# Seven ring slots for eight, and one more hgrn weight unit kept on chip

## The chip, the cores and the metric

One core of one Trainium2 chip. The metric is the time of one launch in device microseconds, median of several runs; lower is better.

## What is computed

A trunk of two layers over 256 positions of width 1024. Layer 0 mixes tokens by sliding-window attention, layer 1 by HGRN2, a gated recurrence. After each mixer comes a PEER block: every position picks 16 of 16384 one-neuron experts for each of 8 heads by product keys.

```
def peer_ffn(xn, w_q, sub_keys, u_tab, v_tab):
...
        expert = i1 * PEER_N_KEYS + i2
        gates = jax.nn.softmax(cv, axis=-1)
        u = u_tab[expert]
        act = jax.nn.gelu(jnp.einsum('pd,phkd->phk', xb, u).astype(jnp.float32), approximate=False)
        return jnp.einsum('phk,phkd->pd', (gates * act).astype(xb.dtype), v_tab[expert])
```

For 256 positions, 2 layers and 128 experts each, the rows u and v (1024 floats each) have to be fetched: 65,536 pairs of 8 KB. Everything is float32.

HGRN2 multiplies the normed input by `w_in` (1024 x 4096) before its recurrence, and its result by `w_out` (1024 x 1024):

```
def hgrn2(xn, w_in, lower_bound, out_gain, w_out):
...
    q, f, i, g = jnp.split(xn @ w_in, 4, axis=-1)
```

## The kernel before

The 256 positions are two tiles of 128 partitions. The main loop has `PHASES` = 4 phases (a layer and a tile each: layer 0 tile 0, layer 0 tile 1, layer 1 tile 0, layer 1 tile 1) of `PER` = 128 slots. Slot q of phase p handles row n = 128p + q, which is one expert for every position of the tile: a gather of 128 x 8 KB = 1 MB.

**The foreground, a row.** GpSimd issues the indirect DMA (L552) into one of `RING` = 8 places of `ring`, 8 KB per partition each. VectorE multiplies the u half by the input and sums (L1135, "the dot"); ScalarE makes the coefficient (L683 gelu, L572 coef) and scales an identity by it (L572 diag); TensorE adds diag times the v half into `acc` (L1545) and so frees the ring place (`slots_free`). 69 of the 512 rows go by VectorE at the end instead (L1144, `v_added`). GpSimd's gather n waits for the row whose place it takes, n - 8, and every 16th also for the routing of its head (`r_done`). Places are given by `slot_of(n)` = (n + 5) % RING, so the first three gathers go into places 5, 6 and 7.

**Places 0 to 4 at the start.** Until the attention projections of the second tile are done, ring places 0 to 4 hold attention's input weights (9216 words per partition, four and a half places). They are read in the order of `ahead(g)` (L1274), and the first gathers into places 0 to 4 wait for `a_proj` to reach 5, 6, 6, 7, 7 (`ring_groups`).

**Beside the rows** each slot of a phase carries a piece of other work at fixed slot numbers: the routing of the next heads (L1495, L1517 and VectorE's top-k), and the token mixer of the *other* tile: attention for tile 1 in phase 0, hgrn for tile 0 in phase 1, hgrn for tile 1 in phase 2. Phase 3 has only routing.

**hgrn's input weights.** `w_in` is cut into 16 units of 1 MB; a tile needs all 16, so with both tiles there are 32 uses, x = 0 to 31 (`project`, L1417 and L1420). Use x reads place `UNIT_PLACE[x]`: 0, 1, 2 are the three homes in `wmix` (whose first contents are attention's output weights), 3 to 6 lie in parts of `wroute` that are free for a while. `UNIT_KEPT` says which uses of the second tile find their unit still on chip from the first; the others are loaded again. SyncE's loads stand in one queue in the order of `UNIT_LOADS` (phase: slot: use) and the other loads of that loop. A slot number there only orders the queue; when a load starts is set by its wait, in `load_unit` (L453) on the out-projection of attention for the first three uses, else on `h_proj` of the last use of the place, or on `r_score`. A waiting load holds up all behind it. Other loads of the queue are the routing weights (L472, 2304 KB each) and hgrn's output weights (L461, 1 MB each).

Of the kernel before, what the change touches and what calls it, by code (L numbers as in the profile page):

```python
# [14 lines left out]
P = 128  # L15
TILES = 2
D = 1024
# [3 lines left out]
ITERS = 4  # L21
# [14 lines left out]
EXPERTS = KEYS * KEYS  # L36
RH = 2
RHC = RH * 2
RING = 8
DIAGS = 4  # L40
PER = PH * TOPK
PHASES = 4
# [6 lines left out]
MIXED = 105  # L49
UNITS = 5  # L50
UNIT_HOMES = 3
UNIT_PLACES = 7
PAIR_ORDER = ((0, 1, 2, 3), (0, 1, 2, 3), (0, 1, 3, 2), (0, 1, 3, 2))
CHUNKS = 6
FIRST_CHUNK = (0, 2, 3, 4, 5)
# [60 lines left out]
def vector_row(n):  # L116
    return n % PER in VECTOR_ROWS[n // PER]


def vector_rows(n):  # L120
    return sum(vector_row(m) for m in range(n))
# [6 lines left out]
def heads_at(tile, i):  # L128
    return i if tile == 0 else (3, 2, 0, 1)[i]
# [6 lines left out]
def unit_part(x):  # L136
    return x % 4 // 2, x % 2


UNIT_PLACE = (0, 1, 2, 0, 1, 2, 0, 1, 5, 6, 2, 0, 3, 4, 1, 0,  # L140
              3, 4, 1, 0, 5, 6, 2, 1, 0, 2, 1, 0, 2, 1, 0, 2)
UNIT_KEPT = {16: 12, 17: 13, 18: 14, 19: 15, 20: 8, 21: 9, 22: 10}
UNIT_LOADS = {0: {40: 0, 61: 1, 82: 2},
              1: {12: 3, 15: 4, 19: 5, 22: 6, 32: 7, 33: 8, 34: 9, 35: 10, 39: 11, 59: 12, 60: 13, 62: 14, 63: 15},
              2: {19: 23, 22: 24, 39: 25, 42: 26, 52: 27, 56: 28, 59: 29, 62: 30, 72: 31}}


def unit_load(x):
    return UNIT_KEPT.get(x, x)


def loads_into_place(load):
    return sum(UNIT_PLACE[m] == UNIT_PLACE[load] for m in range(load + 1) if m not in UNIT_KEPT)


def last_use_of_place(load):
    return max(m for m in range(load) if UNIT_PLACE[m] == UNIT_PLACE[load])

# [10 lines left out]
def trunk(nc, x, cos, sin, masks_attn, masks_hgrn, ident_in, place_in, gains, mixer_gain, sinks, lb_raw, out_gain,  # L169
          attn_in, attn_out, hgrn_in, hgrn_out, route_w, experts, out):  # L170
    with ExitStack() as ctx:
        def sb(name, shape, dtype=F32):
            return ctx.enter_context(nc.sbuf_tensor(name, shape, dtype))
# [4 lines left out]
        def sem(name):  # L178
            return ctx.enter_context(nc.semaphore(name))

        ring = sb("ring", [P, RING * 2 * D])
        wmix = sb("wmix", [P, UNIT_HOMES + 1, 2 * D])
        wroute = sb("wroute", [P, ITERS, (KT + 1) * RHC * P])
        h = sb("h", [P, TILES, D])
# [6 lines left out]
        place = sb("place", [P, 2, TOPK], U32)  # L191
# [147 lines left out]
        wout0_in = [sem(f"wout0_in{g}") for g in range(ITERS)]  # L339
        whgrn_in = [sem(f"whgrn_in{k}") for k in range(UNIT_PLACES)]  # L340
        whgrn_out_in = sem("whgrn_out_in")
        wroute_in = [sem(f"wroute_in{k}") for k in range(ITERS)]
        slot_in = [sem(f"slot_in{k}") for k in range(RING)]
        out_done = sem("out_done")
# [16 lines left out]
        a_outproj = sem("a_outproj")  # L361
# [20 lines left out]
        def unit_weights(place):  # L382
            if place < UNIT_HOMES:
                return wmix[:, place]
            pair, at_ = ITERS - 1 - (place - UNIT_HOMES) // 2, (place - UNIT_HOMES) % 2
            return wroute[:, pair, at_ * 2 * D:(at_ + 1) * 2 * D]

        def slot_of(n):
            return (n + 5) % RING

        def ring_groups(k):
            return (1, 2, 2, 3, 3)[k]
# [50 lines left out]
        def _(sp):  # L443
            def load_unit(x):
                place, (j, half) = UNIT_PLACE[x], unit_part(x)
                tile, i = x // 16, x // 4 % ITERS
                if x < UNIT_HOMES:
                    sp.wait_ge(a_outproj, ITERS + 1 + x)
                elif place < UNIT_HOMES:
                    sp.wait_ge(h_proj, last_use_of_place(x) + 1)  # L450
                else:
                    sp.wait_ge(r_score, CHUNKS + (6 if place < UNIT_HOMES + 2 else 5))
                sp.dma_start(unit_weights(place), hgrn_in[heads_at(tile, i) * 2 + j][:, half * 2 * D:(half + 1) * 2 * D]).then_inc(whgrn_in[place], 16)  # L453
# [9 lines left out]
            def load_route(layer, pair):  # L463
                if layer and pair < 2:
                    sp.wait_ge(r_score, CHUNKS + 3 + pair)
                elif layer:
                    sp.wait_ge(h_proj, 18 if pair == 3 else 22)
                elif pair == ITERS - 1:
                    sp.wait_ge(a_outproj, ITERS)
                elif pair == 2:  # L470
                    sp.wait_ge(a_proj, 2 * ITERS)
                sp.dma_start(wroute[:, pair], route_w[layer * ITERS + pair]).then_inc(wroute_in[pair], 16)  # L472
# [30 lines left out]
            for p in range(PHASES):  # L503
                for q in range(PER):
                    if p == 0 and q == LAST_AHEAD[-1] + 1:
                        load_route(0, 2)
                    elif p == 1 and q == 4:
                        load_route(1, 0)
                    elif p == 1 and q == 104:
                        load_route(1, 1)  # L510
                    elif p == 2 and q == 15:
                        load_route(1, 3)
                    elif p == 2 and q == 36:
                        load_route(1, 2)
                    if q in UNIT_LOADS.get(p, {}):
                        load_unit(UNIT_LOADS[p][q])
                    if p == 0:
                        if q == 103:
                            load_hgrn_out(0, 0)
                    elif p < 3:  # L520
                        hgrn_loads(p, q)
                    if p == 3 and q == 5:
                        sp.wait_ge(norm_done, norm_at(3, 0) + 1)
                        sp.dma_start(out[0], xn[:, 0]).then_inc(out_done, 16)
# [5 lines left out]
        def _(pool):  # L530
# [5 lines left out]
            for n in range(PHASES * PER):  # L536
# [5 lines left out]
                elif n % TOPK == 0:  # L542
                    pool.wait_ge(r_done, n // TOPK + 1)
                if n < RING and k < 5:
                    pool.wait_ge(a_proj, ITERS + ring_groups(k))
                if n >= RING and vector_row(n - RING):
                    pool.wait_ge(v_added, vector_rows(n - RING) + 1)
                elif n >= RING:
# [716 lines left out]
        def _(pe):  # L1265
# [130 lines left out]
            def project(n, r):  # L1396
# [6 lines left out]
                for u in range(2):  # L1403
                    x = 4 * n + r // 7 * 2 + u
                    load, half = unit_load(x), unit_part(x)[1]
                    place = UNIT_PLACE[x]
                    w = unit_weights(place).rearrange("p (k c) -> p k c", k=KT // 2)
# [328 lines left out]
```

## Time and profile before

| | us |
|---|---|
| median of 3 runs (1483.34 to 1484.56) | 1483.97 |
| the profiled execution, its own time | 1483.46 |
| its span, first to last instruction | 1481.7 |
| TensorE busy | 1289.1 (87%) |
| VectorE busy | 1075.9 (73%) |
| ScalarE busy | 612.0 (41%) |
| GpSimd busy | 603.0 (41%) |
| bytes moved by DMA | 603.44 MB, mean 407 GB/s |

TensorE's mean granted clock is 0.967 of full speed. The page shows the 16 DMA engines' busy share in 40 slices of 37 us; a share of 1.01 in a window is a rounding of full. Which places of the program are full and which have holes is read from the windows below. A row of a timeline gives start and length, then engine, line, operation and names, and in brackets how long the engine stood idle before it and what ended that. SPq and GpSimd's DMA rows are the issuing of a transfer, not the transfer; "us to landing" is the time from the start of the issue until all 16 engines have reported their share.

### The profile page before, as it was taken

Reading aid. Unit: us, or ns where it says so; the run is one execution under the profiler, and the core shown is the slowest. Engines: PE = TensorE matmul, PEld = TensorE weight load, DVE = VectorE, ACT = ScalarE, POOL = GpSimd, SP = SyncE. Lnnn points to the kernel's source line nnn. Section 1 sums busy time; section 2 is a strip of 40 time slices with the busy share of each in tenths; the row PEclk is TensorE's granted clock in tenths of the full one; section 3 lists DMA queues with packets and bytes.
Section 4 is the critical chain, followed back from the end, with each engine's and each line's share of the span. In section 5 each row is a group of like instructions: output and inputs, shape, how many; then the busy total and the mean of one; then the engine's idle time right before and its main releaser. Section 6 shows DMA issues by size and latency. Waiting matters only on the chain.

```text
span 1481.7 us, 15275 instructions
## 1 busy us (share of the span) xinstructions
PE 1289.1 (87%) x4728; PEld 712.4 (48%) x4728; DVE 1075.9 (73%) x2659; ACT 612.0 (41%) x1826; POOL 603.0 (41%) x521
## 2 busy tenths in 40 slices
PE   8998987978888999798997799978999789877777
PEld 5664544434545657464454465745545344422222
DVE  3578887865787788796589778788759877675444
ACT  3344344343443343343455335234445443443334
POOL 0144455543444234333445434433444454434442
PEclk9999999999999999999999999999999899999999
DMA  9499999999999999999999999999999999999996
GB/s 371 178 403 421 421 420 422 421 421 421 422 420 421 411 419 402 421 422 422 421 420 421 422 398 401 421 422 420 413 421 421 415 421 421 421 421 421 422 422 268
DMA packets 83393, 603.44 MB, mean 407 GB/s; under 512 B 9904, under 2 KB 10608, under 8 KB 12016
## 3 DMA queue, kind: packets, MB, share of 16 engines
q0 software_dynamic: 74016, 536.90, 87.6%
q1 hardware_dynamic: 8576, 65.05, 10.7%
q8 instruction: 37, 0.61, 0.2%
q10 hardware_dynamic: 720, 0.52, 0.1%
q14 instruction: 44, 0.36, 0.1%
HBM read 601.39 MB, written 1.05 MB: 407 GB/s over the span
## 4 chain that ended last, share of the span: by engine, by line
DMA 45%; PE 32%; DVE 13%; ACT 8%; issue 2%; POOL 0%; DVEq 0%; POOLq 0%; ACTq 0%
DMA ring<-experts,idx 44%; PE acc L1545 19%; DVE ring L1135 7%; PE rbank L1495 3%; ACT diag L572 2%; PE ab L1417 1%; PE acc L1274 1%; ACT L683 1%; ACT coef L572 1%; PE ab L1420 1%; PE y L1285 1%; ACT gel L683 1%; DMA ring<-attn_in 1%; ACT L678 1%; DVE h L1144 1%
## 5 line engine op out<-in xcount | busy, mean ns | idle before, releaser
L1545 PE MATMUL acc<-ring,diag 128*128 128x512 f32 x1772 | 881.6, 625 | 175.2 <-ACT diag L572 163.7
L552 POOL DMA_INDIRECT ring<-experts,idx x510 | 596.7, 1170 | 801.1 <-PE acc L1545 672.3
L1135 DVE CUSTOM_DVE_ANT_0 ring<-ring,xn 128x1024 f32<-128x1024 f32 x512 | 624.3, 1221 | 279.3 <-DMA ring<-experts,idx 276.2
L1545 PEld LDWEIGHTS acc<-ring,diag 128*128 128x128 f32 x1772 | 317.9, 195 | 558.5 <-ACT diag L572 302.2
L683 ACT ACTIVATE gel<-dots 128x1 f32<-128x1 f32 x512 | 103.6, 202 | 746.0 <-DVE dots L1135 745.2
L572 ACT ACTIVATE diag<-ident,coef 128x128 f32<-128x128 f32 x443 | 178.0, 402 | 14.5
L572 ACT ACTIVATE coef<-gate,gel 128x1 f32<-128x1 f32 x512 | 150.9, 295 | 26.6 <-DVE h L1144 10.2
L1495 PEld LDWEIGHTS rbank<-xTs,wroute 128*128 128x128 f32 x832 | 113.3, 195 | 54.3 <-issue 53.3
L1495 PE MATMUL rbank<-xTs,wroute 128*128 128x128 f32 x832 | 114.7, 279 | 0.3 <-issue 0.3
L1144 DVE SCALAR_TENSOR_TENSOR h<-ring,coef,h 128x1024 f32<-128x1024 f32 x69 | 88.4, 1282 | 4.5 <-ACT coef L572 4.5
L1417 PEld LDWEIGHTS ab<-xTs,wmix 128*128 128x128 f32 x384 | 51.0, 195 | 12.8 <-issue 12.1
L1417 PE MATMUL ab<-xTs,wmix 128*128 128x128 f32 x384 | 52.3, 277 | 0.0
L1420 PE MATMUL ab<-wmix,xTs 128*128 128x256 f32 x192 | 51.0, 387 | 0.0
L683 ACT ACT_TABLE_LOAD x35 | 44.9, 1283 | 0.6
L1135 DVE DVE_READ_ACCUMULATOR2_ANT dots<- 128x1 f32 x512 | 42.1, 82 | 0.0
L1420 PEld LDWEIGHTS ab<-wmix,xTs 128*128 128x128 f32 x192 | 34.7, 195 | 10.8 <-issue 8.2
L1473 PE MATMUL y<-wmix,xn 128*128 128x512 f32 x64 | 32.7, 592 | 0.0
L678 ACT ACT_TABLE_LOAD x19 | 24.4, 1283 | 0.3
L1433 PEld LDWEIGHTS cbank<-mix 128*128 128x128 f32 x128 | 18.9, 196 | 10.1 <-issue 10.1
L1433 PEld LDWEIGHTS ab<-mix 128*128 128x128 f32 x128 | 18.4, 196 | 8.5 <-issue 8.0
L535 POOL MEMSET xn<- 128x256 f32 x1 | 0.3, 312 | 54.4 <-PE acc L1269 54.4
L915 DVE TENSOR_TENSOR mix<-mix 128x256 f32<-128x256 f32 x48 | 20.4, 425 | 1.7
(290 smaller groups left out, 1021.6 us busy)
## 6 DMA issues: line engine op xcount, KB each, us to landing
wmix<-hgrn_in SPq DMA_DIRECT2D x21, 1024.0 KB, 9.3
wroute<-route_w SPq DMA_DIRECT2D x8, 2304.0 KB, 13.0
ring<-experts,idx POOLq DMA_INDIRECT x510, 15.1
wmix<-hgrn_out SPq DMA_DIRECT2D x7, 1024.0 KB, 9.5
wmix<-attn_out SPq DMA_DIRECT2D x4, 1024.0 KB, 10.8
wroute<-hgrn_in SPq DMA_DIRECT2D x4, 1024.0 KB, 14.1
ring<-attn_in SPq DMA_DIRECT2D x2, 1536.0 KB, 9.1
ring<-attn_in SPq DMA_DIRECT2D x2, 768.0 KB, 8.1
```

Source lines behind the costliest of these rows:

```text
L552: pool.indirect_dma_start(out=ring[:, k * 2 * D:(k + 1) * 2 * D], out_offset=None, in_=experts, in_offset=bass.IndirectOffsetOnAxis(ap=idx ...
L572: return act.activation(to, of, ACT.Copy, scale=scale)
L678: act.activation(ge[:, hs], cvs[:, hs], ACT.Exp, scale=rroute[:, tile:tile + 1]).then_inc(g_exp, 1)
L683: link(act.activation(gel[:, k:k + 1], dots[:, k:k + 1], ACT.Gelu))
L1135: dve.tensor_tensor_reduce(out=u_rows(k), in0=u_rows(k), in1=xn[:, tile], scale=1.0, scalar=0.0, op0=ALU.mult, op1=ALU.add, accum_out=dots ...
L1144: dve.scalar_tensor_tensor(h[:, tile], v_rows(k), coef[:, c:c + 1], h[:, tile], ALU.mult, ALU.add).then_inc(v_added, 1)
L1417: last = nc.tensor.matmul(ab[:, j, c * P:(c + 1) * P], w[:, k, c * P:(c + 1) * P], xTs[:, 0, key], start=first, stop=end, skip_group_check ...
L1420: last = nc.tensor.matmul(ab[:, j, 2 * P:4 * P], xTs[:, 0, key], w[:, k, 2 * P:4 * P], start=first, stop=end, skip_group_check=True)
L1433: last = nc.tensor.matmul((cbank[:], ab[:, 1])[level % 2][:, own], keys, queries, start=True, stop=True)
L1473: last = nc.tensor.matmul(y[:, j * HALF:(j + 1) * HALF], h_oT(tile)[:, c], wmix[:, UNIT_HOMES, c * D + j * HALF:c * D + (j + 1) * HALF], s ...
L1495: last = nc.tensor.matmul(bank_of(u, c), weights_of(u)[:, (k * RHC + c) * P:(k * RHC + c + 1) * P], xTs[:, 1, k], start=k == 0, stop=k == ...
L1545: last = nc.tensor.matmul(acc[:, j * HALF:(j + 1) * HALF], diag[:, m % DIAGS], v_rows(k)[:, j * HALF:(j + 1) * HALF], start=n % PER == 0, ...
```

## The change

The ring gets seven places; its eighth, 8 KB per partition, becomes `kept_unit`, unit place 7. Use 0 is loaded there, without a wait, and stays until use 24 (the same unit, for the second tile), whose load disappears. Use 3, which now finds place 0 free, is loaded in phase 0 in use 0's stead; use 27 no longer has to wait for use 24, only for use 19.

```
-RING = 8
+RING = 7
...
-UNIT_PLACES = 7
+UNIT_PLACES = 8
...
-UNIT_PLACE = (0, 1, 2, 0, 1, 2, 0, 1, 5, 6, 2, 0, 3, 4, 1, 0,
-              3, 4, 1, 0, 5, 6, 2, 1, 0, 2, 1, 0, 2, 1, 0, 2)
-UNIT_KEPT = {16: 12, 17: 13, 18: 14, 19: 15, 20: 8, 21: 9, 22: 10}
-UNIT_LOADS = {0: {40: 0, 61: 1, 82: 2},
-              1: {12: 3, 15: 4, 19: 5, 22: 6, 32: 7, 33: 8, 34: 9, 35: 10, 39: 11, 59: 12, 60: 13, 62: 14, 63: 15},
-              2: {19: 23, 22: 24, 39: 25, 42: 26, 52: 27, 56: 28, 59: 29, 62: 30, 72: 31}}
+UNIT_PLACE = (7, 1, 2, 0, 1, 2, 0, 1, 5, 6, 2, 0, 3, 4, 1, 0,
+              3, 4, 1, 0, 5, 6, 2, 1, 7, 2, 1, 0, 2, 1, 0, 2)
+UNIT_KEPT = {16: 12, 17: 13, 18: 14, 19: 15, 20: 8, 21: 9, 22: 10, 24: 0}
+UNIT_LOADS = {0: {30: 0, 40: 3, 61: 1, 82: 2},
+              1: {15: 4, 19: 5, 22: 6, 32: 7, 33: 8, 34: 9, 35: 10, 39: 11, 59: 12, 60: 13, 62: 14, 63: 15},
+              2: {19: 23, 39: 25, 42: 26, 52: 27, 56: 28, 59: 29, 62: 30, 72: 31}}
...
+        kept_unit = sb("kept_unit", [P, 2 * D])
...
+            if place == UNIT_PLACES - 1:
+                return kept_unit[:]
...
-                if x < UNIT_HOMES:
-                    sp.wait_ge(a_outproj, ITERS + 1 + x)
+                if x == 0:
+                    pass
+                elif x <= UNIT_HOMES:
+                    sp.wait_ge(a_outproj, ITERS + 1 + x % UNIT_HOMES)
```

TensorE, VectorE and ScalarE keep their instructions in the same order. What moves is on the two queues that start transfers.

SyncE's queue from the last routing weights of layer 0 to the first hgrn loads of phase 1, before ("waits" names the semaphore; the first row waits for attention's projections):

```order
L472 DMA wroute<-route_w 128x4608 [waits a_outproj]
L472 DMA wroute<-route_w 128x4608 [waits a_proj]
L453 DMA wmix<-hgrn_in 128x2048 [waits a_outproj] x3
L461 DMA wmix<-hgrn_out 128x2048 [waits a_outproj]
L472 DMA wroute<-route_w 128x4608 [waits r_score]
L453 DMA wmix<-hgrn_in 128x2048 [waits h_proj] x5
```

and of the change:

```order
L477 DMA wroute<-route_w 128x4608 [waits a_outproj]
L477 DMA wroute<-route_w 128x4608 [waits a_proj]
L458 DMA kept_unit<-hgrn_in 128x2048
L458 DMA wmix<-hgrn_in 128x2048 [waits a_outproj] x3
L466 DMA wmix<-hgrn_out 128x2048 [waits a_outproj]
L477 DMA wroute<-route_w 128x4608 [waits r_score]
L458 DMA wmix<-hgrn_in 128x2048 [waits h_proj] x4
```

Phase 0 has one unit load more, right behind the routing weights, and phase 1 one less.

The same queue in phase 2, from the second-last routing weights of layer 1, before:

```order
L472 DMA wroute<-route_w 128x4608 [waits h_proj]
L453 DMA wmix<-hgrn_in 128x2048 [waits h_proj] x2
L472 DMA wroute<-route_w 128x4608 [waits h_proj]
L453 DMA wmix<-hgrn_in 128x2048 [waits h_proj] x2
L461 DMA wmix<-hgrn_out 128x2048 [waits h_outproj]
```

and of the change:

```order
L477 DMA wroute<-route_w 128x4608 [waits h_proj]
L458 DMA wmix<-hgrn_in 128x2048 [waits h_proj]
L477 DMA wroute<-route_w 128x4608 [waits h_proj]
L458 DMA wmix<-hgrn_in 128x2048 [waits h_proj] x2
L466 DMA wmix<-hgrn_out 128x2048 [waits h_outproj]
```

One of the two loads ahead of the last routing weights is gone (use 24).

GpSimd's gathers from the first, before:

```order
L552 DMA ring<-experts,idx 128x2048 [waits first_eight_done]
L552 DMA ring<-experts,idx 128x2048 x2
L552 DMA ring<-experts,idx 128x2048 [waits a_proj] x5
L552 DMA ring<-experts,idx 128x2048 [waits slots_free,r_done]
L552 DMA ring<-experts,idx 128x2048 [waits v_added]
```

and of the change:

```order
L557 DMA ring<-experts,idx 128x2048 [waits first_eight_done]
L557 DMA ring<-experts,idx 128x2048
L557 DMA ring<-experts,idx 128x2048 [waits a_proj] x5
L557 DMA ring<-experts,idx 128x2048 [waits slots_free]
L557 DMA ring<-experts,idx 128x2048 [waits v_added,r_done]
```

Two gathers start without a free place to wait for, not three, and the waits on `a_proj` begin one gather earlier.

## Rows read from the trace of the kernel before

**Rows 1.** The page: busy time of the engines, and the gathers' DMA queue.

```profile
PE 1289.1 (87%) x4728; PEld 712.4 (48%) x4728; DVE 1075.9 (73%) x2659; ACT 612.0 (41%) x1826; POOL 603.0 (41%) x521
...
q0 software_dynamic: 74016, 536.90, 87.6%
```

**Rows 2.** Windows: length, busy PE, PEld, DVE, ACT, POOL; clock, DMA share, GB/s.

```profile
110.00:480.00 370.00, 317.79 (x1123) 170.41 (x1122) 285.29 (x707) 157.10 (x478) 170.42 (x142) 0.94 1.01 421
...
505.00:520.00 15.00, 15.00 (x87) 11.21 (x86) 10.16 (x28) 4.19 (x13) 3.99 (x4) 1.00 0.98 390
...
585.00:592.00 7.00, 7.00 (x46) 5.84 (x45) 6.83 (x15) 2.33 (x11) 4.62 (x4) 1.00 0.92 334
...
855.00:880.00 25.00, 25.00 (x130) 17.28 (x131) 18.61 (x45) 9.52 (x30) 10.11 (x8) 0.94 1.01 420
880.00:897.00 17.00, 17.00 (x81) 11.79 (x81) 14.46 (x50) 5.12 (x19) 4.70 (x5) 1.00 0.90 332
...
1055.00:1466.00 411.00, 346.66 (x987) 156.30 (x987) 275.12 (x636) 172.50 (x523) 182.92 (x164) 0.98 1.01 420
```

**Rows 3.** Timeline of VectorE near the end: the dots of rows 507 and 508.

```profile
1463.66 1.23 DVE L1135 CUSTOM_DVE_ANT_0 ring<-ring,xn 128x1024 f32<-128x1024 f32 x1 [1.25 <-DMA ring<-experts,idx]
...
1466.14 1.23 DVE L1135 CUSTOM_DVE_ANT_0 ring<-ring,xn 128x1024 f32<-128x1024 f32 x1 [1.24 <-DMA ring<-experts,idx]
```

**Rows 4.** Timeline of GpSimd: issues of gathers 0, 3, 4 and 6.

```profile
68.93 1.08 POOL L552 DMA_INDIRECT ring<-experts,idx  x1 [12.46 <-DVE idx L1006]
...
73.21 0.94 POOL L552 DMA_INDIRECT ring<-experts,idx  x1 [0.71 <-PE acc L1274]
78.37 1.17 POOL L552 DMA_INDIRECT ring<-experts,idx  x1 [4.22 <-PE acc L1274]
...
83.53 0.94 POOL L552 DMA_INDIRECT ring<-experts,idx  x1 [1.85 <-PE rbank L1274]
```

**Rows 5.** Timeline of TensorE: the projections `ahead(0)` and `ahead(1)`, then `ahead(2)`.

```profile
67.51 10.59 PE L1274 MATMUL acc<-ring,xTs 128*128 128x384 f32 x32
77.94 5.32 PE L1274 MATMUL rbank<-ring,xTs 128*128 128x384 f32 x16
```

**Rows 6.** DMA issues in 68.8 to 69.2 us: gather 0, us to landing.

```profile
ring<-experts,idx POOLq DMA_INDIRECT x1, 5.7
```

**Rows 7.** Timeline of VectorE: the dots of rows 2 and 13.

```profile
79.65 1.23 DVE L1135 CUSTOM_DVE_ANT_0 ring<-ring,xn 128x1024 f32<-128x1024 f32 x1 [0.91 <-DMA ring<-experts,idx]
...
115.93 1.23 DVE L1135 CUSTOM_DVE_ANT_0 ring<-ring,xn 128x1024 f32<-128x1024 f32 x1 [3.23 <-DMA ring<-experts,idx]
```

**Rows 8.** Timeline of SyncE's queue: routing weights, uses 3 to 7, uses 23 and 24.

```profile
24.01 79.65 SPq L472 DMA_DIRECT2D wroute<-route_w  x3
...
451.96 66.55 SPq L453 DMA_DIRECT2D wmix<-hgrn_in  x5
...
835.71 17.39 SPq L453 DMA_DIRECT2D wmix<-hgrn_in  x2
```

**Rows 9.** DMA issues in 852.7 to 852.9 us: the load of use 24, us to landing.

```profile
wmix<-hgrn_in SPq DMA_DIRECT2D x1, 1024.0 KB, 9.0
```

**Rows 10.** Timeline of TensorE and VectorE: rows 278 and 279, and row 281's dot.

```profile
854.87 5.32 PE L1545 MATMUL acc<-ring,diag 128*128 128x512 f32 x8 [2.13 <-ACT diag L572]
...
862.54 1.22 DVE L1135 CUSTOM_DVE_ANT_0 ring<-ring,xn 128x1024 f32<-128x1024 f32 x1 [2.19 <-DMA ring<-experts,idx]
```

**Rows 11.** Timeline of GpSimd: issues of gathers 295, 296, 297 and 298.

```profile
890.05 0.94 POOL L552 DMA_INDIRECT ring<-experts,idx  x1 [3.22 <-PE acc L1545]
892.66 0.94 POOL L552 DMA_INDIRECT ring<-experts,idx  x1 [1.67 <-PE acc L1545]
895.47 0.94 POOL L552 DMA_INDIRECT ring<-experts,idx  x1 [1.86 <-PE acc L1545]
898.94 1.01 POOL L552 DMA_INDIRECT ring<-experts,idx  x1 [2.53 <-PE acc L1545]
```

**Rows 12.** DMA issues in 892.5 to 892.9 us: gather 296, us to landing.

```profile
ring<-experts,idx POOLq DMA_INDIRECT x1, 8.1
```

## The prediction

> **What bounds the kernel now.** I read the page first. TensorE is the busiest engine, 87% of the span, and the gathers' queue alone takes 87.6% of 16 DMA engines' time [rows 1]. So I asked the windows which of the two is full at each stage. From 110 to 480 us and from 1055 to 1466 us the DMA share is 1.01 at 420 to 421 GB/s, while TensorE works 318 of 370 and 347 of 411 us: there the transfers are the bound [rows 2]. The timeline agrees: two dots in succession each waited some 1.25 us for their gather and are 1466.14 - 1463.66 = 2.48 us apart, the pace of 1 MB [rows 3]. Three of the windows have holes in the DMA, 505 to 520 (390 GB/s), 585 to 592 (334) and 880 to 897 (332), and in each of the three TensorE is busy for the whole window. From 855 to 897 us TensorE does not pause at all, 25.00 of 25 and 17.00 of 17 us [rows 2]. In such a spell TensorE is the bound, and what carries the DMA over it is the ring: transfers run ahead only as far as places are free.
>
> So there are two kinds of stretch. In the full ones a megabyte less is 2.48 us less, and the DMA must be kept fed. In TensorE's spells a megabyte less buys nothing, and each place less makes the hole longer. The start is a third case: the places are still occupied there.
>
> **The sum goes against** the profiled execution's own time of 1483.46 us; the median of the runs is 1483.97, 0.5 more, and I add the change to that. A measurement of this kernel can tell about 0.2%, 3.0 us, from no change; even the whole megabyte, 2.48 us, is under that.
>
> **Use 24's load disappears: 0 us of gain.** Its issue is over at 835.71 + 17.39 = 853.1 us, and it lands 9.0 us after that began, near 861.8 [rows 8, 9]. TensorE's unbroken spell begins at 854.87, after a last wait of 2.13 us [rows 10], so the megabyte is moved almost wholly under the spell. Without it the gathers come 2.48 us earlier, reach the end of the ring earlier, and the hole of 880 to 897 (10% of 17 us, 1.7 us, averaged over the engines) grows by as much. Bounds: 0, if TensorE has all it needs from 854.87 on; a gain of 2.48, if the spell could begin earlier. For the second speaks one row: VectorE stood 2.19 us for row 281's gather, at 862.54, inside the spell [rows 10]; TensorE had other work meanwhile. I take 0, by the windows.
>
> **Use 3's load moves from phase 1 to phase 0, and use 0's ahead of it: 0 us.** Before, uses 3 to 7 are issued from 451.96 us; now use 3 takes use 0's old turn, and use 0 goes right behind the last routing weights of layer 0, whose issue ends the group at 24.01 + 79.65 = 103.66 us [rows 8]. Between there and 452 us every row is 2.48 us later than it would be, and from then on it is not. What covers this is that the DMA is full on either side [rows 2]; were the cover gone (a hole at 452 to 500 us that it now fills), it would cost up to 2.48. Nothing is queued behind use 0 that could start sooner, as use 3 waits for attention. Use 27 starts right behind the output weights rather than some slots later, in a full stretch again: 0. It passes no load in the queue. The one new instruction less on SyncE's queue is not on any path.
>
> **The start: +2.0 us.** Gather 3 was issued at 73.21, after `ahead(0)`; gather 4 at 78.37, when `ahead(1)` was through, half of the 10.59 us from 67.51 being 72.8 and the whole 78.1; gather 6 at 83.53, after `ahead(2)` [rows 4, 5]. With seven places each of these waits belongs to a gather one earlier: gather 3 is issued at 78.37, gather 5 at 83.53. Gather 0 took 5.7 us from issue to landing with nothing before it [rows 6], so 5.7 is the least a gather takes. Gather 2 landed just before its dot at 79.65, for which VectorE waited [rows 7]; in a full queue gather 3 lands at 79.6 + 2.5 = 82.1. Now it can't before 78.37 + 5.7 = 84.1: 2.0 us later. The next ones follow at their pace: gather 4 is issued right behind gather 3, some 1.3 us later, gather 5 at 83.53, and each has one or two transfers ahead of it by then. VectorE and TensorE are behind their gathers in these first rows, but at row 13 the dot waits 3.23 us for its gather again [rows 7], and the DMA is full from there. So the 2.0 us are late DMA that nothing gives back. Bounds: 0, if it were made up before row 13; 5.16, the whole shift of the issue. I take the worked value.
>
> The Trainium skill has a shorter latency (*DMA: Bandwidth & Descriptors*, "Anatomy of one DMA — SWDGE (gpsimd) path": about 2.0 us and then the bytes at 436 GB/s), which is 4.4 us for 1 MB. By that page gather 3 would land at 82.8, the start would cost 0.7 us instead of 2.0, and the sum below would be 1.2 to 1.3 us less. The trace does not agree: 5.7 us [rows 6].
>
> **The spell of 855 to 897: +0.5 us.** In the spell GpSimd issues a gather whenever TensorE frees a place: 890.05, 892.66, 895.47, 898.94 [rows 11]. With seven places a gather waits for the row after the one it waited for, so gather 295 gets 296's issue time, 296 gets 297's, and 297 gets 298's, all moved by the 2.0 us of the start. Relative to those 2.0 us: gather 296 landed at 892.66 + 8.1 = 900.8 [rows 12], so 295, one pace ahead, at 898.3. Now 295 can at 892.66 + 5.7 = 898.4, 0.1 later, and 296 at 895.47 + 5.7 = 901.2, 0.4 later. Then the routing weights of 2304 KB are in the queue and feed the DMA beside gather 297. Bounds: 0.1, and 2.8, if the 8.1 us of [rows 12] are what a gather takes there whatever is ahead of it (895.47 + 8.1 - 900.8). With fewer gathers in front I take the value nearest 5.7, 0.5.
>
> **Elsewhere: 0.** In the full stretches a gather has 7 others before it; with 6 the DMA is still full. A ring place less also cuts how far GpSimd runs ahead of `r_done`, which makes that wait shorter. TensorE's and VectorE's instructions are the same.
>
> **Sum:** +2.0 + 0.5 + 0 = +2.5 us. 1483.46 becomes 1486.0, and the median 1486.5 us.
>
> **The rivals.**
>
> *The megabyte is banked.* If TensorE's spell starts earlier when its rows do, the 2.48 us come back: 2.0 - 2.5 = -0.5, so 1483.5 us; with the start hidden as well 1481.5. For it: the 2.13 us wait right before the spell and the 2.19 us in it [rows 10]. Against it: two windows with no pause, and a hole in the DMA behind them [rows 2]. The chance is 0.18.
>
> *The ring runs dry: slower.* A gather with few others before it takes 8.1 us, not 5.7, because one of the 16 engines is behind the others and the landing waits for it. Then the spell costs 2.8 instead of 0.5. The two other windows where TensorE is full and the DMA has a hole [rows 2] would cost too; as an estimate a quarter of that each, 0.7, since their holes are shorter, 1.4 together. The sum is 2.0 + 2.8 + 1.4 = 6.2, so 1490.2 us. It decides from the point where a gather issued one TensorE turn (2.6 to 3.5 us here [rows 11]) later finds fewer than 8.1 us to its due landing. For it: [rows 12]. Against it: 8.1 is three transfers at 2.48 and little else, so most of it is queue. A rule speaks for this side: the Trainium skill (*Perfetto Trace Analysis*, "Optimization Strategy") reads the same gap repeating on the engine that should be full as too few buffers. The trace has such gaps in three short windows only [rows 2]. The chance is 0.22.
>
> *The start costs nothing and nothing else changes,* or one copy of a unit is loaded after all, so that the load saved isn't: 1484 us. The order shows one unit less on the queue and a place that no other use takes. The chance is 0.05.
>
> **How the numbers follow.** The forecast has 0.55, with 1485.3 to 1488 as its own range: the start between 1.5 and 2.5, the spell between 0.1 and 2. About two fifths of that lies over 1483.97 + 3.0 = 1486.9. So slower: 0.21 + 0.22 = 0.43. Faster by over 3.0 us needs more than the whole megabyte; I leave 0.03 of the first rival for what I don't see. The same: 0.34 + 0.15 + 0.05 = 0.54. The range reaches from just under the first rival to a little over the second: 1483.2 to 1491.0.
>
> **What would show it.** In the new profile gather 3 is issued near 78.4 and gather 4 near 79.7, and gathers land 2 us later from row 3 on, about 4.5 later between 120 and 452 us, and 2 later again from there to 850. SyncE issues one load of an hgrn input unit less. The bytes fall by 1.05 MB. The window of 880 to 900 shows a lower DMA share than 0.90, with TensorE still at full. From 920 on all stands some 2.5 us later than before, to the end, and the full stretches keep 420 GB/s. The forecast is wrong if the shift at 850 is not about 2 us (the start), if it becomes smaller between 850 and 920 (the megabyte is banked), or if it grows by 2 or more in one of the windows with holes (the ring runs dry).

## The result, and the profile after

| | before | after |
|---|---|---|
| median of 9 runs each, us | 1483.92 | 1487.50 |
| lowest and highest, us | 1483.34, 1484.56 | 1485.96, 1490.02 |
| the profiled execution: its time, its span, us | 1483.46, 1481.7 | 1485.96, 1484.2 |
| bytes moved | 603.44 MB | 602.39 MB |

The ratio of after to before is 1.0025, with a 95% interval of 1.0017 to 1.0033: 3.6 us slower. The profiled execution is the fastest of its nine and shows 2.5 of the 3.6; the rows below explain those 2.5, and the medians of the experiments the whole.

First the page of after, the lines of [rows 1] and its loads of hgrn's input weights:

```profile
PE 1288.4 (87%) x4728; PEld 711.6 (48%) x4728; DVE 1076.6 (73%) x2659; ACT 611.5 (41%) x1826; POOL 596.4 (40%) x521
...
q0 software_dynamic: 74016, 536.90, 87.6%
...
wmix<-hgrn_in SPq DMA_DIRECT2D x19, 1024.0 KB, 9.6
...
ring<-experts,idx POOLq DMA_INDIRECT x510, 12.6
```

The work is the same, and a megabyte less is moved: the load into `kept_unit` and these 19 stand for 21 before. What changed is the last line: a gather takes 12.6 us from issue to landing where it took 15.1. The difference, 2.5 us, is one pace (the time between two landings in a full stretch): with a place less, each gather is issued that much later. The transfer itself isn't faster.

The windows of after (columns as in [rows 2]):

```profile
70.00:85.00 15.00, 15.00 (x48) 8.61 (x47) 10.24 (x39) 6.31 (x14) 5.66 (x7) 1.00 0.85 303
85.00:106.00 21.00, 20.75 (x99) 13.52 (x98) 16.47 (x52) 7.41 (x23) 7.41 (x7) 1.00 0.99 396
...
110.00:480.00 370.00, 313.84 (x1105) 167.76 (x1104) 282.24 (x702) 155.78 (x474) 166.62 (x140) 0.93 1.01 418
505.00:520.00 15.00, 15.00 (x85) 11.02 (x85) 10.57 (x25) 5.09 (x16) 4.49 (x4) 1.00 1.01 419
585.00:592.00 7.00, 7.00 (x47) 5.92 (x46) 6.86 (x14) 2.59 (x12) 4.45 (x3) 1.00 0.85 316
855.00:880.00 25.00, 21.93 (x113) 14.72 (x113) 20.39 (x45) 9.10 (x30) 10.57 (x9) 1.00 1.01 420
880.00:897.00 17.00, 17.00 (x87) 12.11 (x86) 12.64 (x42) 5.09 (x16) 4.68 (x5) 1.00 0.87 330
1055.00:1466.00 411.00, 347.15 (x988) 156.80 (x986) 274.78 (x636) 172.17 (x522) 182.83 (x166) 0.98 1.01 420
```

and the same two windows at the start in before:

```profile
70.00:85.00 15.00, 15.00 (x48) 8.61 (x47) 10.15 (x39) 6.36 (x14) 7.00 (x8) 1.00 0.93 348
85.00:106.00 21.00, 20.75 (x99) 13.53 (x99) 16.47 (x52) 7.41 (x23) 7.38 (x7) 1.00 1.01 412
```

The full stretches keep their 418 to 420 GB/s. The start loses twice: (348 - 303) x 15 us = 0.68 MB up to 85 us, and (412 - 396) x 21 = 0.34 MB from there to 106, under a TensorE that is busy in both. The prediction priced only the first. GpSimd at the start (answers to [rows 4]), then the dots of rows 2, 12 and 13 (to [rows 7]) and of row 508 (to [rows 3], 2.5 us later):

```profile
73.26 0.94 POOL L557 DMA_INDIRECT ring<-experts,idx  x1 [1.96 <-PE acc L1279]
78.42 1.67 POOL L557 DMA_INDIRECT ring<-experts,idx  x1 [4.22 <-PE acc L1279]
80.39 0.94 POOL L557 DMA_INDIRECT ring<-experts,idx  x1 [0.30 <-issue]
83.58 0.94 POOL L557 DMA_INDIRECT ring<-experts,idx  x1 [2.24 <-PE rbank L1279]
...
102.33 1.34 POOL L557 DMA_INDIRECT ring<-experts,idx  x1 [2.96 <-PE acc L1550]
```

```profile
80.78 1.23 DVE L1140 CUSTOM_DVE_ANT_0 ring<-ring,xn 128x1024 f32<-128x1024 f32 x1 [1.49 <-DMA ring<-experts,idx]
...
116.57 1.23 DVE L1140 CUSTOM_DVE_ANT_0 ring<-ring,xn 128x1024 f32<-128x1024 f32 x1 [6.16 <-DMA ring<-experts,idx]
...
121.53 1.22 DVE L1140 CUSTOM_DVE_ANT_0 ring<-ring,xn 128x1024 f32<-128x1024 f32 x1 [2.54 <-DMA ring<-experts,idx]
...
1468.61 1.23 DVE L1140 CUSTOM_DVE_ANT_0 ring<-ring,xn 128x1024 f32<-128x1024 f32 x1 [1.25 <-DMA ring<-experts,idx]
```

Gather 3 is issued at 78.42, as forecast. The dots of rows 3 to 11, though, stand at their old times within 0.1 us. It is row 12 that stands out: its dot was at 110.28, and is at 116.57. Before, its gather was issued at 98.39, ahead of the 2304 KB of routing weights on SyncE's queue; now it waits for its place until 102.33, and the routing weights (103.38) and the kept unit (103.75) are moved beside it. Row 13, at 115.93 before, is at 121.53: 5.6 later, some 2.1 of which come with the kept unit's own megabyte (edit 1 below, without that load, has 3.5 at this row).

How much later than before the dots of further rows stand, from the two timelines (the "shift" in what follows): +8.0 at row 48, +5.9 at row 136, +2.3 at row 144 (use 3's load is no longer there), +3.1 at row 272, +2.6 at row 288, +6.0 at row 304 (use 27's load, now early), +2.6 at row 400, +2.5 at row 500.

### The profile page after: what moved, and what is told of

It reads as the page before. It is cut to its first block, busy times and chain, and to the rows that moved or that the text cites. A ratio compares the mean times of both kernels' runs of the same rounds, so it can differ in the third digit from the quotient of the medians.

```text
span 1484.2 us, 15274 instructions
## 1 busy us (share of the span) xinstructions
PE 1288.4 (87%) x4728; PEld 711.6 (48%) x4728; DVE 1076.6 (73%) x2659; ACT 611.5 (41%) x1826; POOL 596.4 (40%) x521
## 2 busy tenths in 40 slices
DMA packets 83249, 602.39 MB, mean 406 GB/s; under 512 B 9888, under 2 KB 10592, under 8 KB 12000
## 3 DMA queue, kind: packets, MB, share of 16 engines
HBM read 600.34 MB, written 1.05 MB: 405 GB/s over the span
## 4 chain that ended last, share of the span: by engine, by line
DMA 40%; PE 36%; DVE 13%; ACT 8%; issue 2%; POOL 1%; POOLq 0%; DVEq 0%; ACTq 0%
DMA ring<-experts,idx 40%; PE acc L1550 21%; DVE ring L1140 7%; PE rbank L1500 3%; PE ab L1422 2%; ACT diag L577 2%; PE ab L1425 1%; ACT L688 1%; PE acc L1279 1%; PE y L1290 1%; ACT coef L577 1%; POOL ring L557 1%; DVE h L1149 1%; ACT gel L688 1%; DMA ring<-attn_in 1%
## 5 line engine op out<-in xcount | busy, mean ns | idle before, releaser
L1422 PEld LDWEIGHTS ab<-xTs,wmix 128*128 128x128 f32 x352 | 47.8, 198 | 12.4 <-issue 11.7
L1422 PE MATMUL ab<-xTs,wmix 128*128 128x128 f32 x352 | 48.9, 281 | 0.0
L1425 PE MATMUL ab<-wmix,xTs 128*128 128x256 f32 x176 | 45.9, 383 | 0.0
L1425 PEld LDWEIGHTS ab<-wmix,xTs 128*128 128x128 f32 x176 | 31.7, 195 | 9.5 <-issue 7.2
## 6 DMA issues: line engine op xcount, KB each, us to landing
ring<-experts,idx POOLq DMA_INDIRECT x510, 12.6
```

Of the source, the lines that this page charges most:

```text
L1422: last = nc.tensor.matmul(ab[:, j, c * P:(c + 1) * P], w[:, k, c * P:(c + 1) * P], xTs[:, 0, key], start=first, stop=end, skip_group_check ...
L1425: last = nc.tensor.matmul(ab[:, j, 2 * P:4 * P], xTs[:, 0, key], w[:, k, 2 * P:4 * P], start=first, stop=end, skip_group_check=True)
```

## The experiments

Each was measured beside the kernel before, on one of three chips; the medians of before there were 1483.60, 1483.46 and 1483.45 us. Each interval reaches 0.0009 to 0.0016 to either side, 1.3 to 2.4 us. So the difference between two of these kernels is uncertain by some 2 us, and where an effect is smaller than that the rows have to carry it. An omission below ("no load for use 24") leaves a load out and computes one unit with other weights: it is there for its time alone.

| kernel | median us | ratio to before, 95% interval |
|---|---|---|
| seven slots, all loads | 1487.45 | 1.0027 [1.0016, 1.0038] |
| eight slots, no load for use 24 | 1481.38 | 0.9982 [0.9973, 0.9991] |
| eight slots, no load for use 25 | 1481.36 | 0.9984 [0.9975, 0.9993] |
| after, three gathers free at the start | 1486.81 | 1.0021 [1.0012, 1.0030] |
| seven slots, no load for use 24 | 1487.64 | 1.0024 [1.0015, 1.0033] |
| eight slots, two gathers free at the start | 1485.64 | 1.0013 [1.0004, 1.0022] |
| after, uses 1 and 25 kept | 1485.10 | 1.0006 [0.9997, 1.0015] |
| the same, three gathers free | 1482.94 | 0.9995 [0.9986, 1.0005] |
| uses 1 and 25 kept, loaded at 27 us | 1483.26 | 0.9997 [0.9988, 1.0006] |
| the same, three gathers free | 1481.79 | 0.9992 [0.9983, 1.0001] |
| six slots, all loads | 1515.72 | 1.0203 [1.0187, 1.0219] |
| after, unedited | 1486.20 | 1.0020 [1.0011, 1.0029] |

**1. Seven slots, all loads.** One line of before:

```
-RING = 8
+RING = 7
```

> The ring alone: seven slots, and every load of hgrn's input weights where the kernel before has it, so all the computation is the reference's. Theory of the prediction (the saved megabyte brings nothing, since it lies ahead of 854.87 us, where TensorE has rows enough; the cost is the third free gather at the start): the same time as the changed kernel, which measured 1.0025 of before, so 1.002 to 1.003 (+2.5 to +4.5 us), and the profiled span within 0.7 us of the changed kernel's 1484.2. Rival (the megabyte is banked, and the changed kernel is the sum of a ring that costs more and a gain of some 2.5 us): about 1.0042 (+6 us), and gathers behind row 289 some 2.5 us later than in the changed kernel.

1.0027: the same as after. So the unit that is kept, with all the loads it moves, shows no gain beside seven slots, within some 2 us. Its shift is +1.9 us at gather 3's landing, +3.5 at the dots of rows 13 to 24, +3.2 at row 280, +2.9 at row 500: all that stays has come by 120 us (between rows 29 and 241 it goes from +1.8 to +5.7, and returns to +3.3). The spell to 897 us adds 1.7 at row 297 and gives it back by row 400.

**2. The megabyte by itself, with eight slots.** Use 24 reads what use 19 left in its place:

```
-UNIT_KEPT = {..., 22: 10}
+UNIT_KEPT = {..., 22: 10, 24: 19}
-              2: {19: 23, 22: 24, 39: 25, ...}
+              2: {19: 23, 39: 25, ...}
```

> Before, with eight slots, and the load for use 24 left out: use 24 reads what use 19 read, so this kernel leaves out that load and computes one unit with other weights. Theory of the prediction: a megabyte less at 835.71 us is worth nothing, since TensorE has rows through the stretch behind it: ratio 1.000, within 0.5 us. Rival (banked): the megabyte's 2.5 us at 420 GB/s move all gathers behind it ahead: ratio 0.9983 (-2.5 us). In the rows the two differ at the dots behind 897 us: unchanged from before, or 2 us and more earlier.

0.9982, 2.2 us less: the prediction's theory fell, and the rival's number came ("the megabyte is banked"). But not by the rival's way. TensorE's spell doesn't start earlier (the dots of rows 285 to 296 are 0.2 us from before's); the gathers under it land 2.2 us earlier, and wait in the ring until 897 us, when the DMA becomes the bound again. The dot of row 298 shows it, of before and then of this kernel:

```profile
913.16 1.23 DVE L1135 CUSTOM_DVE_ANT_0 ring<-ring,xn 128x1024 f32<-128x1024 f32 x1 [1.34 <-DMA ring<-experts,idx]
```

```profile
911.44 1.22 DVE L1135 CUSTOM_DVE_ANT_0 ring<-ring,xn 128x1024 f32<-128x1024 f32 x1
```

**3. A megabyte in a full stretch.** The same edit for use 25, which reads what use 10 read.

> Before, with eight slots, and the load for use 25 (issued at 905.65 us, where the DMA engines are full from 897 us on) left out: use 25 reads the unit of use 10, so this kernel leaves out that load and computes one unit with other weights. Theory: a megabyte less in a stretch without holes moves all the gathers behind it ahead by its 2.5 us, to the end: ratio 0.9983 (-2.5 us). Rival (something other than the DMA engines sets the pace there, or a later hole takes it back): ratio 1.000.

0.9984, 2.2 us less, as expected. Within the intervals, ahead of the spell or behind it, a megabyte is worth the same with eight slots.

**4. The same omission with seven slots.** Edits 1 and 2 together.

> The ring of seven with every load where the kernel before has it, but that of use 24 left out (it reads what use 19 read: one unit is computed with other weights). With eight slots the same omission gave 0.9982 (-2.2 us), against the prediction. New theory (a ring of seven has its slots full by 886 us, since TensorE's spell to 897 us is behind time and the DMA engines have run ahead of it: the megabyte turns into a hole): within 0.8 us of the ring of seven with all loads, ratio 1.0022 to 1.0030. Rival (the megabyte is banked with seven slots too, and what cancels it in the changed kernel is the earlier loads of uses 0, 3 and 27): 2.1 us less than the ring of seven, ratio 1.0013, and the dots behind row 304 about 2 us earlier than in the ring of seven.

1.0024, against 1.0027 with the load: no gain. A gain of 2.2 us as with eight slots would stand just outside the 2.1 us by which this difference is uncertain, so the rows decide. The issue of gather 292 (GpSimd's timeline) and its time to landing (DMA issues) tell why, both first of edit 2, with eight slots, and then of this kernel:

```profile
878.06 0.94 POOL L552 DMA_INDIRECT ring<-experts,idx  x1 [2.85 <-PE acc L1545]
```

```profile
ring<-experts,idx POOLq DMA_INDIRECT x1, 9.6
```

```profile
888.40 0.94 POOL L552 DMA_INDIRECT ring<-experts,idx  x1 [4.17 <-PE acc L1545]
```

```profile
ring<-experts,idx POOLq DMA_INDIRECT x1, 5.4
```

With eight slots it is issued nearly ten microseconds before its landing is due and lands right behind gather 291 (885.2, 887.7). With seven it waits until TensorE has freed its place at 888.40, when gather 291 is all but in (889.5), and lands 4.3 us behind it, at 893.8, where the pace would be 2.5. Against before, this execution's gathers land 4.7 us later at row 278, 2.2 at row 291, when the missing load has gained its 2.5, 4.1 at row 293 and 4.9 at row 295: the gain is gone. (Edit 2's land 0.3 us later at row 278, 2.1 earlier at row 291 and still 2.1 earlier at row 295.) In the window of 880 to 897, seven slots with the load and without it:

```profile
880.00:897.00 17.00, 17.00 (x87) 12.00 (x86) 12.64 (x42) 5.09 (x16) 4.68 (x5) 1.00 0.92 358
```

```profile
880.00:897.00 17.00, 17.00 (x92) 12.25 (x91) 12.41 (x36) 4.81 (x15) 4.20 (x5) 1.00 0.84 316
```

(358 - 316) x 17 us = 0.71 MB of the 1.05 are a hole now. A window stands still while the kernels shift, so a wider one is safer: from 870 to 897 us seven slots go from 381 to 355 GB/s and from 897 to 910 from 417 to 398, 0.95 MB in all. With eight slots the same omission takes (364 - 341) x 27 us = 0.62 MB from 870 to 897 and nothing behind it, and from 910 to 1055 us the DMA rises from 418 to 421 GB/s and makes 0.44 MB of it good.

**5. The start by itself, with eight slots.**

```
-            return (n + 5) % RING
+            return (n + 6) % RING
```

> Before, with eight slots, but rows placed from slot 6 on, so that only two gathers can start before TensorE has finished with attention's weights in the ring; nothing else is changed and all the computation is the reference's. Theory of the prediction (the third free gather's later start is paid in full): +2.0 us, ratio 1.0013, and the dot of row 3 some 2 us later. Theory after the first runs (with three gathers free from the start the seven slots still cost 3 us, so they cost at the fill of the ring behind 100 us and not at the third gather, and TensorE's spell to 115 us hides a later start): ratio 1.0000 to 1.0005.

1.0013, 2.2 us more: the first of the two theories, that of the prediction. Gather 3 is issued at 78.13 and lands 1.9 us later; the dots behind row 13 are 1.1 later, at row 64 1.9, at the end 1.5 (its profiled execution is one of its faster ones).

**6. Three gathers free, with seven slots.** Group 2's input weights are split, five slices of eight in the ring and three in the kept unit's room, so that no weight lies in slots 4 to 6:

```
-            return (n + 5) % RING
+            return (n + 4) % RING
...
-            sp.dma_start(win0(2), attn_in[2]).then_inc(wattn0_in[2], 16)
+            sp.dma_start(ring[:, 2 * AIN:2 * AIN + 5 * AW], attn_in[2][:, 0:5 * AW]).then_inc(wattn0_in[2], 16)
+            sp.dma_start(kept_unit[:, 0:3 * AW], attn_in[2][:, 5 * AW:AIN]).then_inc(wattn0_late, 16)
```

> The changed kernel, with seven slots and use 24 kept, in which the last three of the eight slices of attention's third input-weight group land in the kept unit's room, not in the ring; so slots 4, 5 and 6 are free from the start, and three gathers start before TensorE has finished with the groups, as in the kernel before. All the computation is the reference's. Theory (what the ring of seven costs is mostly that third free gather): 2.0 us less than the changed kernel, a ratio to before of 1.0003 to 1.0012 (+0.5 to +1.8 us), and the dot of row 3 at its time of before. Rival (the seven slots cost their time in the steady state, and the start is made good later anyway): as the changed kernel, ratio 1.0025.

1.0021 against the 1.0025 and 1.0020 of after: not shown to be worth anything. Its windows at the start:

```profile
70.00:85.00 15.00, 15.00 (x47) 8.65 (x46) 10.25 (x41) 5.88 (x13) 6.55 (x7) 1.00 0.89 339
85.00:106.00 21.00, 20.75 (x98) 13.52 (x97) 16.47 (x52) 7.41 (x22) 6.18 (x6) 1.00 0.95 371
```

It moves (339 - 303) x 15 us = 0.54 MB more than after up to 85 us and (396 - 371) x 21 = 0.53 MB less from there. TensorE, busy in both windows, frees the places in its own time, and what lands early only fills them sooner. By 106 us both have come equally far. The last step of this, that the places are what levels it, is read from the windows and was not tested alone.

**7. Another unit kept.** The kept unit serves uses 1 and 25 in place of 0 and 24, so that the load that goes is the one behind the spell. With that, uses 1 and 4 are loaded earlier, and not uses 0 and 3:

```
-UNIT_KEPT = {..., 24: 0}
-UNIT_LOADS = {0: {30: 0, 40: 3, 61: 1, 82: 2},
+UNIT_KEPT = {..., 25: 1}
+UNIT_LOADS = {0: {30: 1, 40: 0, 61: 4, 82: 2},
...
-              2: {19: 23, 39: 25, ...}
+              2: {19: 23, 22: 24, ...}
```

> The changed kernel, but the kept unit holds what uses 1 and 25 read, not what uses 0 and 24 read: the load for use 25 (issued at 908 us, behind TensorE's spell) vanishes in place of the load for use 24 (838 us, ahead of it), and uses 1 and 4 have their loads earlier in place of 0 and 3. All the computation is the reference's. With eight slots the two omissions were worth the same (-2.2 us each). Theory (the ring of seven is full at 886 to 895 us and gives back what is saved ahead of that, not what is saved behind it): 1.5 to 2.5 us less than the changed kernel, ratio 1.0008 to 1.0015. Rival (which of the two megabytes goes does not matter, the changed kernel has its gain already inside its +3.6 us): ratio 1.0025, as the changed kernel.

1.0006, 1.6 us over before, where after was 3.6 and then 2.8 over it: 1 to 2 us for which of two units is kept. The interval is clear of after's first one (from 1.0017 on) and overlaps a little with its second (from 1.0011). The window of 883 to 897 us, of after and of this one:

```profile
883.00:897.00 14.00, 14.00 (x64) 9.39 (x64) 11.59 (x39) 3.60 (x12) 3.74 (x4) 1.00 0.84 311
```

```profile
883.00:897.00 14.00, 14.00 (x77) 10.21 (x76) 9.83 (x30) 4.15 (x13) 3.74 (x4) 1.00 0.97 383
```

With use 24's load the DMA is busy there to 0.97, and use 25's is saved where there is no hole. The dots agree: this kernel's shift falls from +5.0 at row 280 to +2.6 at row 400, a whole megabyte's worth, where after's goes from +3.1 to +2.6. Ahead of the spell it stands 1.9 us worse than after in the profiled executions, so how much of the difference in the medians is due to the unit alone isn't shown; the moved loads were not tested apart from it.

**8. Both.** Edits 6 and 7.

> Both edits at once: the last three slices of attention's third input-weight group in the kept unit's room, with three gathers free from the start, and the unit of uses 1 and 25 kept. All the computation is the reference's. Theory (the start is worth 0.6 us, the choice of the kept unit 2): ratio 1.0003 to 1.0012. Rival (neither pays): 1.0020 to 1.0025. If the two add up to 3.5 us or more, this kernel equals the kernel before.

0.9995: 2.2 us less than edit 7 alone. The start is then worth 2 us with seven slots, and in edit 6 it was worth between 0 and 0.7. A difference of two such medians is uncertain by 1.9 us, so how much the start is worth with seven slots stays open.

**9 and 10. The kept unit loaded at the start.** `load_unit(1)` right behind the second routing load, at 26.68 us and not at 103.7, on edit 7; and on that three free gathers, with the three slices in the 1536 words that group 3 leaves unused in `wroute[:, 2]`:

```
             load_route(0, 1)
+            load_unit(1)
             load_route(0, 3)
```

> The kernel that keeps uses 1 and 25, with the kept unit's load issued at some 24 us, behind the second route load, where the kernel before has its DMA engines near idle (178 GB/s from 37 to 74 us), in place of 103.7 us. All the computation is the reference's. Theory (that megabyte stands ahead of the gathers of rows 12 and later, whose stretch has next to no holes, so it costs its 2.5 us there and nothing at 24 us): 2.0 to 2.5 us less than the same kernel without this edit (1.0006), ratio 0.9988 to 0.9994. Rival (the load at 103.7 us lies under TensorE's spell to 110 us, or the rows behind make it good): 1.0006.

> As the kernel with the kept unit's load at some 24 us, and the last three slices of attention's third input-weight group in the unused words behind the fourth group, so that three gathers start freely too. All the computation is the reference's. Theory (the two earlier versions added up, 0.9995 with three free and its load at 103.7 us): 2.0 to 2.5 us less than that, ratio 0.9978 to 0.9984, faster than the kernel before and the changed one. Rival (with seven slots the ring is full behind 100 us whatever starts earlier, so the third free gather is worth nothing): the same as the kernel with the early load alone.

0.9997 and 0.9992. The last one, with all three edits, is 4.4 us less than after on the same chip (1481.79 to 1486.20, intervals apart) and 1.7 less than before (interval to 1.0001, so not shown). The early load brought 1.8 us on edit 7 and 1.2 on edit 8, where 2.0 to 2.5 were expected of both: both measured ratios lie outside the expected ones, on the side of less gain. Each of the two differences is uncertain by 1.9 us, so neither alone is clear of nothing. The window of 37 to 70 us takes it, 162 GB/s before the edit and 206 after:

```profile
37.00:70.00 33.00, 31.24 (x159) 20.45 (x159) 14.64 (x51) 10.76 (x35) 0.71 (x2) 1.00 0.53 206
```

**11. Six slots, all loads.** `RING = 6`.

> Six slots, with every load where the kernel before has it; all the computation is the reference's. The step from eight slots to seven cost 1.0027 (+3.9 us). Theory (2.0 us of it are the start, where a gather less is free, and the rest is a row less that the ring can hold across TensorE's spells at 110 and 886 us; each is paid again): at least twice as much, ratio 1.005 to 1.009 (+8 to +13 us). Rival (the first slot taken away was worth as much as the second, and at the start alone): +4 to +5 us over the ring of seven or less, ratio up to 1.005.

1.0203, 32 us: far over both expectations. The first slot taken away cost 4 us, the second 28. The DMA isn't full in the long stretch any more, here seven slots and six:

```profile
110.00:480.00 370.00, 312.68 (x1114) 168.38 (x1112) 283.25 (x705) 155.88 (x475) 167.82 (x140) 0.94 1.01 418
```

```profile
110.00:480.00 370.00, 305.85 (x1083) 163.31 (x1082) 272.39 (x682) 152.58 (x462) 157.83 (x136) 0.94 0.99 404
```

**12. After again.**

> The changed kernel itself, unedited, for a second profile and as the measure of this call's other kernels. Theory: ratio 1.0025, within 0.0010. Rival (its first profiled execution, 1485.96 us, the fastest of its nine, shows less than what the usual one loses): a profiled execution of 1487 to 1489 us, whose extra time lies in holes of the DMA engines at 100 to 170 us or at 886 to 896 us.

1.0020, the same as the first time. Its profiled execution took 1486.86 us, 0.9 more than the first. The difference was 0.0 at row 64, 1.1 at row 192, 0.4 at row 272 and 1.1 at row 288, so neither stretch that the rival names has it alone. What makes it is open.

## Why the prediction was right, and where its reasons were not

The time was right: 1486.5 us forecast, 1487.50 and 1486.20 measured, slower by 0.25% and 0.20%, about the bound at which I had split "same" from "slower". By its steps:

- **The start, +2.0 us: right.** Gather 3 at 78.42 (forecast 78.4), gather 4 at 80.39 (79.7), the landing of row 3 2.4 us later, and with eight slots this alone cost 2.2 us.
- **"VectorE and TensorE are behind their gathers in these first rows, but at row 13 the dot waits again": the step that missed a term.** From 85 to 106 us TensorE is the bound too (20.75 of 21 us busy, and the dots of rows 3 to 11 don't move), and a place less counts there as in any spell. I priced the later issue of gather 3 and not that of gather 12, which went from ahead of the routing weights to among them. Seven slots with all loads shift the dots behind row 13 by 3.5 us, two free gathers by 1.1. So what the shift at 850 us should have been is not 2 but 3 us, and it was 3.1: by the prediction's own sign of being wrong ("if the shift at 850 is not about 2 us") what a place less costs before 120 us was priced 1 us too low.
- **Use 24's load, 0 us: the number was right and the reason wrong.** I took it that a megabyte under TensorE's spell buys nothing, as the hole behind it grows. With eight slots it bought 2.2 us. A spell of TensorE doesn't wipe out what is saved: rows land earlier and are stored, and pay when the DMA is the bound again at 897 us. What wipes it out is a full ring. The rule I had written myself, that the ring carries the DMA over a spell "only as far as places are free", gives the answer if the places are counted: eight hold the megabyte, seven don't. The changed kernel itself shows it: against before its gathers land 3.1 us later at row 278, 0.6 at rows 281 to 289, where the megabyte is saved, and 2.4 again at row 295. The hole of 880 to 897 was also larger than the 1.7 us that the prediction read from its share of 0.90: by the bytes, (420 - 332) x 17 us = 1.5 MB, it was 3.6 us. No term of the sum hung on that.
- **Use 0's load ahead of use 3's: right that it is repaid, wrong by a little at its place.** 4.5 us later between 120 and 452 us was forecast, 5.6 to 8.3 measured, and 3.6 us of it are gone by row 144. That such a load costs nothing at 103.7 us isn't borne out: row 13 is 2.1 us later with it than in edit 1, and at 27 us it was 1.8 and 1.2 us better, each uncertain by 1.9.
- **The spell, +0.5 us: 0.** With all loads, seven slots grow from +3.2 to +5.1 at row 297 and are at +3.0 by row 400. In after the shift went from 3.1 at row 272 to 2.6 at row 288 and 2.6 at row 400, and the window of 880 to 897 fell to 0.87, as said.
- **The rivals.** "Banked" has its 2.5 us, but with eight slots only, and there it was 2.2. "The ring runs dry" named the right resource and a place too late: what its 1.4 us were laid to, the windows at 505 and 585 us, changed from 390 to 419 and from 334 to 316 GB/s, and in edit 1, where no load is moved, the shift was +3.3 us at row 152, ahead of both, +4.3 at row 168, and +3.3 again at row 240. The 8.1 us of [rows 12] were queue: with one gather ahead that had 1.1 us to go, a gather took 5.4 us in the same spell (edit 4).

So +2.5 was 2.0 + 0.5 + 0, and the runs say 2.2 for the start, 1.7 for the row that the ring no longer holds from row 12 on (1487.45 less 1485.64, each against its own before), 0 for the spell and 0 for the megabyte. The 1.7 is a difference of two medians, uncertain by 2.1 us; the dots bear it out, 3.5 against 1.1 us behind row 13 and 3.0 against 1.7 at row 400. So the total came out near the forecast in part by luck: a term of 1.7 us was missing, one of 0.5 was not there, and the zero for the megabyte held for another reason. That keeping the neighbouring unit would give 1 to 2 us back I hadn't seen.

## What to carry to other kernels

- A buffer ring is a bank. When the compute engine is the bound for a while, what transfers have gained is kept only in free places, and is paid out when the transfers are the bound again. Before trading a place for fewer bytes, count how many rows the ring holds at the end of each such spell: if it is full, bytes saved ahead of the spell are lost, and bytes saved behind it count (here 0 against 2.4 us by the dots of edits 4 and 7).
- Which of several equal loads is saved, and when the kept one is loaded, can be worth much of the saving: here 1 to 2 us of 2.5 by keeping the neighbouring unit, and perhaps as much again by loading it while the DMA is near idle, which two experiments suggest (1.8 and 1.2 us) and neither shows alone.

## What the runs showed of the hardware

- **The slack of a ring can be worked out, and it ends suddenly.** In the full stretch a place is issued again 4.57 us after its row has landed, with eight, seven and six slots alike (median over rows 400 to 499). The rest of its turn is what a gather has to land in: 8 x 2.48 - 4.57 = 15.3 us, 7 x 2.48 - 4.57 = 12.8, 6 x 2.48 - 4.57 = 10.3. The pages agree: 15.1, 12.6 and, for six,

```profile
ring<-experts,idx POOLq DMA_INDIRECT x510, 10.3
```

  A gather with next to nothing ahead takes 5.4 to 5.8 (5.7 and 5.8 for gather 0 of before and after, 5.4 in edit 4), so some 9.5, 7.0 and 4.5 us are to spare. The routing weights, 2304 KB, are worth 5.6 us of the DMA at the full rate. They fit into the first two and not into the third. That this is what makes six slots cost 28 us more fits the numbers; it was not tested alone.
- **A landing waits for the slowest of 16 DMA engines.** The last gathers of before are still landing at 1471.1 us, when this is all that moves (the window's last two columns, DMA share and GB/s):

```profile
1466.00:1469.00 3.00, 2.51 (x6) 0.96 (x7) 1.63 (x3) 0.90 (x3) 0.00 (x0) 1.00 0.40 163
1469.00:1472.00 3.00, 2.52 (x7) 0.98 (x6) 2.97 (x5) 1.74 (x6) 0.00 (x0) 1.00 0.06 26
```

  0.06 is one engine of sixteen: at the end of this kernel fifteen have nothing left for three microseconds and more while one still moves data. After ends 2.5 us later and less unevenly: 311 GB/s from 1469 to 1472 us, where before has 104 from 1466.5 to 1469.5, and 53 from 1472 to 1475. That an engine is behind the others in the full stretches too, under a mean share of 1.01, is not shown by this. Either way the mean over the engines isn't a safe account of what a change of the ring costs: the dots are.
- **Executions differ by more than the first nine of before showed.** Over the study before had 1482.25 to 1485.72 us, after 1485.19 to 1490.02. A single profiled execution tells a microsecond, not less.
